# A hybrid mLSTM/S5 layer on eight cores: own columns and query splits first, u stacked by DMAs, row matmuls behind the second key head

## The chip, the cores and the metric

The kernel runs on the eight cores of one Trainium2 chip, one program on all of them with other data. A core has TensorE (matmuls into PSUM), VectorE, ScalarE and GpSimd, and SyncE, whose queue issues nearly all DMAs. No core waits for another. The metric is the device time in microseconds of the slowest core.

## The reference, cut to what matters

One decoder layer over a prompt of 512 tokens and 8 single-token samples, width 1024, all in float32:

```python
h = rmsnorm(x, g_mix)
proj = h @ w_in + b_in          # -> q, k, v, o, gates ig/fg, u (512), gl
lf = log_sigmoid(fg)
hA, C, n, m = mlstm_mixer(q, k, v, ig, lf, C0, n0, m0)   # 4 heads of 256, causal, max-stabilised
yA = (sigmoid(o) * headnorm(hA)) @ w_a
yS, sr, si = s5_mixer(u, ...)   # 32 groups of 16 channels, each drives 64 complex states
yS = gelu(yS); yS = yS * sigmoid(yS @ w_glu + b_glu); yB = yS @ w_b
mix = (sigmoid(gA) * yA + sigmoid(gB) * yB) @ w_out
x = x + mix
x = x + (silu(rms(x) @ w_ff1) * (rms(x) @ w_ff3)) @ w_ff2
```

Outputs are the final normed tokens and the states of both branches.

## The kernel before, in words

**Tiling.** Each core owns 64 prompt tokens and one sample, T = 65 columns, and sees all 520 token slots, rolled so that its own come last: columns 0 to 447 are PAST, 448 to 512 the own ones, then the other seven samples. `hT` holds x and later h by feature (128 partitions x 8 x 520), `XG` x times the gain, `rb` the reciprocal norms of all columns on all partitions.

**Weights.** They stream as 140 units of 512 KB (128x1024), loaded by SyncE in one fixed order into a ring of six slots at first; the load of a unit waits until the unit that had the slot is used (`unit_used`). Units 0 to 3 are for u, 4 to 11 for the queries, 12 to 19 for the keys, 20 to 27 for the output gate. A whole unit is used as float32 (4 matmuls). A split unit is first rounded by ScalarE to a high part (`ahead` in its program, `act.copy`, L540) and VectorE subtracts (`low`, L843); three products then replace the float32 one (L1189). Of the query units the second, fourth and eighth are split, of the key units all but the first and fifth. The rows that multiply them are split alike (`HH`/`HL` for own h, `RH`/`RL` for the others), in the same two steps. Each engine works its program strictly in order, and semaphores tie them.

**The start.** Squares on ScalarE, sums on TensorE, then `rb` (Sqrt on ScalarE, reciprocal on VectorE). TensorE computes u for 513 columns, one unit after another, into two pairs of PSUM banks; the product of unit c + 2 waits for u c to be taken. VectorE's `take_u` (L872 to L879) scales by `rb`, adds the bias and writes `uP` (past columns, masked) and `uO` (own columns). Then u is stacked by its position in a step of four tokens: `U4` has partitions 32j to 32j + 31 for position j, so that one matmul makes four steps at once. ScalarE copies positions 2 and 3 (L575, 32 copies), GpSimd 0 and 1 (L808, 32), VectorE the own columns (L879, 16). VectorE also computes the eight full h products (L901), the gate rows, their cumulative sums and maxima (4 partitions x 512, L910 to L935).

**GpSimd** prepares the S5 branch: powers of the complex decay, from an Exp and two Sin of ScalarE (L559 to L561), then the table of input blocks `BP` (L789 to L792), then its U4 copies, then it waits for the states and scans them.

**Queries and keys.** `dense((0, 1), own_h)` makes the own queries from units 4 to 11. Behind them TensorE does the row matmuls: columns made of the gate rows (L1255 to L1259), the transposes of the queries (L1205), the rows spread over the partitions (L1269, L1270), and the products with b_k (L1277). The key units follow, two to a head, each head's result evicted by VectorE and ScalarE (`take_gs`), turned (`turn_g`) and evicted again (`take_g`). Then come the block table's transposes (L1313), the states' inputs (L1327, from `U4`), the scores (L1336), the output gate, and the rest of the layer.

Of the kernel before, what the change touches and what calls it, by code (L numbers as in the profile page):

```python
# [22 lines left out]
ALU = mybir.AluOpType  # L23
# [3 lines left out]
P = 128  # L27
D = 1024
# [12 lines left out]
CT = 4  # L41
# [140 lines left out]
def build(nc, wst, xt, xtok, col_p, row_p, b_v, bias_gates, g_fin, wg, wk_part, wv_part, bz, cz, c_own, c_part, x_own,  # L182
          y_o, cp_o, cs_o, ns_o, m_o, s5_o):
    ctx = ExitStack()
    with ctx:
# [137 lines left out]
        uP = sb("u_before", [P, CT, PAST])  # L323
# [24 lines left out]
        def bank(b, w=T, n=4):  # L348
# [14 lines left out]
        e_ready, u_ready, u4_pool, u4_act, q_ready, qbk_done = (sem(n) for n in (  # L363
            "e_ready", "u_ready", "u4_pool", "u4_act", "q_ready", "qbk_done"))
# [100 lines left out]
        def _(sp):  # L465
# [27 lines left out]
            for n in range(N_Q, N_GB):  # L493
                load(n)
# [32 lines left out]
        def _(act):  # L527
# [38 lines left out]

            act.wait_ge(h_ready, KC)
            act.copy(HH[:], hT[:, :, PAST:PAST + T]).then_inc(high_ready, 1)


            def take_steps(c):
                act.wait_ge(u_ready, c + 1)
                for j in (2, 3):
                    for q in range(4):
                        last = act.copy(U4[32 * j:32 * j + 32, 4 * c + q, 0:NB], uP[32 * q:32 * q + 32, c, j:PAST:STEP])  # L575
                        if j == 3 and q == 3:
                            last.then_inc(u4_act, 1)
                        else:
                            own.add(last)
            take_steps(0)  # L580
            take_steps(1)
            ahead(N_Q + 4)
            take_steps(2)
# [4 lines left out]
            take_steps(3)  # L588
# [20 lines left out]
            for h in range(H):  # L609
                if h + 1 < H:  # L610
                    take_gs(h + 1)
                if h == H - 1:
                    for n in range(8):
# [106 lines left out]
        def _(pool):  # L720
# [83 lines left out]
            for c in range(CT):  # L804
                pool.wait_ge(u_ready, c + 1)
                for j in (0, 1):
                    for q in range(4):
                        last = pool.tensor_copy(U4[32 * j:32 * j + 32, 4 * c + q, 0:NB], uP[32 * q:32 * q + 32, c, j:PAST:STEP])  # L808
                        if j == 1 and q == 3:
                            last.then_inc(u4_pool, 1)  # L810
                            pool.wait_ge(u4_pool, c + 1)
                        else:
                            own.do(last)
# [15 lines left out]
        def _(dve):  # L829
# [21 lines left out]
            for k in range(KC):  # L851
# [9 lines left out]
                if k % 2 == 1:  # L861
                    dve.wait_ge(sq_ready, k + 1)
                    a, b = (xsq[:, SLOTS * i:SLOTS * i + SLOTS] for i in (k - 1, k))
                    tt(a, a, b, ALU.add).then_inc(sq2_ready, 1)
            dve.wait_ge(roots, 1)
            dve.reciprocal(rb[:], rb[:]).then_inc(rb_ready, 1)
            dve.wait_ge(rb_ready, 1)

            def take_u(c):
# [4 lines left out]
                own.add(stt(uP[:, c, :], u_raw[:, 0:PAST], cv("b_u")[:, c:c + 1], cv("valid"), ALU.add, ALU.mult))  # L874
                own.do(ts(uO[:, c, :], u_raw[:, PAST:], cv("b_u")[:, c:c + 1], None, ALU.add))
                if c == 0:
                    dve.wait_ge(zero_ready, 1)
                for q in range(4):
                    last = dve.tensor_copy(U4[96:128, 4 * c + q, NB:NX], uO[32 * q:32 * q + 32, c, :])  # L879
                    if q < 3:  # L880
                        own.add(last)
                    else:
                        last.then_inc(u_ready, 1)
# [18 lines left out]
            dve.wait_ge(s5_pool, 2)  # L902
            dve.reciprocal(t[8], t[8]).then_inc(s5_dve, 1)
# [9 lines left out]
            own.do(dve.tensor_tensor_scan(cum[:], on4, lfm[:], 0.0, ALU.mult, ALU.add))  # L913
            own.add(tt(av[:], ig[:, 0:SEQ], cum[:], ALU.subtract))
# [7 lines left out]
            dve.wait_ge(high_ready, H_OWN_PARTS)  # L922
            low(HL[:], hT[:, :, PAST:PAST + T], HH[:]).then_inc(low_ready, 1)
            ahead(N_Q + 2)
            take_u(2)
            ahead(N_Q + 4)
# [9 lines left out]
            take_u(3)  # L936
# [9 lines left out]
            dve.wait_ge(const_ready, 1)  # L946
            for i in range(SC):
                last = ts(norm[:, i, :], ones[:], norm_col[:, i:i + 1], None, ALU.mult)
# [5 lines left out]
            dve.wait_ge(smalls_done, 1)  # L954
            own.add(dve.tensor_copy(wi_col[:], ps[0:NS, 3, 320:321]))
# [733 lines left out]
```

## Time and profile before

| | us |
|---|---|
| median of 3 runs | 431.67 (431.01 to 432.02) |
| the profiled execution: span of the slowest core (6) | 434.9 |
| the profiled execution's own time | not recorded beside its span |
| spans of the eight cores | 420.9 to 434.9 |
| TensorE busy | 387.3 (89%) |
| VectorE busy | 254.4 (58%) |
| ScalarE busy | 189.4 (44%) |
| GpSimd busy | 169.7 (39%) |
| moved by DMA | 86.19 MB, mean 198 GB/s |

Times within the trace count from the start of core 6's span. A group in square brackets with an arrow is the idle time of the engine just before an instruction, and what ended it. PEclk is the clock that was granted to TensorE, in tenths of full speed, for each fortieth of the span (10.9 us).

### The profile page before, as it was taken

The numbers are of one execution on the slowest core, as the hardware profiler recorded it, in microseconds if no ns is written. First come the engines' busy times: TensorE is split into PE (matmuls) and PEld (weight loads), VectorE is DVE, ScalarE is ACT, GpSimd is POOL, SyncE is SP. The second block draws the span as 40 slices with busy tenths as digits, with TensorE's granted clock in tenths as the row PEclk, the third lists the DMA queues.
The fourth block names the chain that finished last, engine by engine and source line by source line (L and its number), as shares of the span: only waits on it lengthen the run. The fifth ranks groups of instructions, "written<-read, shape, count | busy, mean of one in ns | idle before, by whom it ended". The sixth has DMA issues, their size and how long they took to land.

```text
span 434.9 us, 4694 instructions; the slowest of 8 cores (420.9 to 434.9 us)
## 1 busy us (share of the span) xinstructions
PE 387.3 (89%) x1734; PEld 243.5 (56%) x1734; DVE 254.4 (58%) x321; ACT 189.4 (44%) x277; POOL 169.7 (39%) x230
## 2 busy tenths in 40 slices
PE   3999943569989999898899999899989999999994
PEld 0488711147578764774454768485534555555582
DVE  2358999834532048177036422735764687887985
ACT  3262704232554304143125405541436676676774
POOL 3338999981002999899899100000000000000000
PEclk9999967855999979989999999998788888888999
DMA  7941133610840008958994931969999999999400
GB/s 196 331 172 50 52 93 96 193 50 0 245 142 2 0 0 250 303 199 249 334 334 124 324 139 37 325 203 294 326 358 318 331 343 336 319 323 341 171 0 24
DMA packets 23186, 86.19 MB, mean 198 GB/s; under 512 B 2688, under 2 KB 2944, under 8 KB 22524
## 3 DMA queue, kind: packets, MB, share of 16 engines
q1 hardware_dynamic: 22588, 84.44, 60.0%
q0 software_dynamic: 288, 1.22, 0.7%
q10 hardware_dynamic: 288, 0.24, 0.3%
q8 instruction: 13, 0.21, 0.2%
q14 instruction: 9, 0.07, 0.0%
HBM read 84.41 MB, written 1.48 MB: 197 GB/s over the span
## 4 chain that ended last, share of the span: by engine, by line
PE 68%; DVE 16%; DMA 9%; ACT 4%; issue 2%; DVEq 0%; ACTq 0%; SPq 0%
PE ps L1189 29%; PE ps L1187 6%; DVE w_low L843 5%; DMA w<-wst 4%; PE ps L1363 4%; PE ps L1336 3%; DMA x_tokens<-xtok 3%; PE ps L1327 3%; PE ps L1225 2%; PE ps L1404 2%; PE ps L1238 2%; PE ps L1239 2%; PE ps L1382 2%; PE ps L1425 2%; DMA gate_weights<-wg 1%
## 5 line engine op out<-in xcount | busy, mean ns | idle before, releaser
L843 DVE TENSOR_TENSOR w_low<-w,w_high 128x1024 fp32r<-128x1024 f32 x105 | 145.7, 1404 | 72.2 <-ACT w_high L540 71.3
L540 ACT CAST w_high<-w 128x1024 fp32r<-128x1024 f32 x105 | 108.8, 1047 | 84.2 <-PE ps L1189 53.5
L1189 PE MATMUL ps<-w_high,rows_high 128*65 128x512 f32 (+1 forms) x124 | 54.9, 443 | 1.5 <-DVE w_low L843 1.5
L1189 PE MATMUL ps<-w_low,rows_high 128*65 128x512 f32 (+1 forms) x124 | 49.6, 400 | 0.0
L1189 PE MATMUL ps<-w_high,rows_low 128*65 128x512 f32 (+1 forms) x124 | 49.4, 398 | 0.0
L1189 PE MATMUL ps<-w_high,h_own_high 128*65 128x512 f32 x42 | 21.0, 501 | 24.6 <-DVE w_low L843 24.6
L426 POOL TENSOR_TENSOR tree_product<-s_states,abar_powers 128x896 f32<-128x896 f32 (+11 forms) x16 | 19.6, 1225 | 40.9 <-ACT s_states L620 39.7
L1189 PEld LDWEIGHTS ps<-w_high,rows_high 128*65 128x65 f32 x124 | 18.2, 147 | 16.9 <-DVE w_low L843 3.9
L1189 PEld LDWEIGHTS ps<-w_high,h_own_high 128*65 128x65 f32 x42 | 6.3, 150 | 35.0 <-DVE w_low L843 30.1
L1189 PEld LDWEIGHTS ps<-w_low,rows_high 128*65 128x65 f32 x124 | 18.1, 146 | 13.0 <-issue 3.5
L1189 PEld LDWEIGHTS ps<-w_high,rows_low 128*65 128x65 f32 x124 | 18.0, 145 | 11.4 <-issue 0.4
L430 POOL TENSOR_TENSOR s_states<-s_states,tree_product 128x896 f32<-128x896 f32 (+11 forms) x16 | 23.7, 1478 | 1.3
L1187 PE MATMUL ps<-w,h_features 128*65 128x512 f32 x44 | 24.0, 681 | 0.0
L429 POOL TENSOR_TENSOR tree_product<-tree_product,tree_cross 128x896 f32<-128x896 f32 (+11 forms) x20 | 20.9, 1044 | 1.6
L823 POOL DMA_DIRECT2D out_cp<-c_prompt x1 | 0.6, 559 | 52.3 <-DVE c_prompt L1088 52.3
L1238 PE MATMUL ps<-x_gained,w 128*128 128x257 f32 x64 | 20.2, 399 | 0.0
L1239 PE MATMUL ps<-x_gained,w 128*128 128x256 f32 x64 | 20.1, 397 | 0.0
L575 ACT COPY u_by_step<-u_before 32x112 f32<-32x112 f32 x32 | 12.4, 387 | 16.7 <-DVE u_by_step L879 16.0
L1189 PE MATMUL ps<-w_high,hidden_high 128*65 128x512 f32 x44 | 18.5, 421 | 0.2 <-DVE w_low L843 0.2
L1189 PE MATMUL ps<-w_high,hidden_low 128*65 128x512 f32 x44 | 18.3, 415 | 0.0
L1189 PE MATMUL ps<-w_low,hidden_high 128*65 128x512 f32 x44 | 18.2, 414 | 0.0
L1189 PE MATMUL ps<-w_high,h_own_low 128*65 128x512 f32 x42 | 18.2, 433 | 0.0
(347 smaller groups left out, 699.2 us busy)
## 6 DMA issues: line engine op xcount, KB each, us to landing
w<-wst SPq DMA_DIRECT2D x140, 512.0 KB, 14.1
x_tokens<-xtok SPq DMA_DIRECT2D x1, 2048.0 KB, 12.9
h_features<-xt SPq DMA_DIRECT2D x3, 520.0 KB, 9.7
c_own_sample<-c_own SPq DMA_DIRECT2D x1, 1024.0 KB, 16.0
v_part_weights<-wv_part SPq DMA_DIRECT2D x1, 1024.0 KB, 9.9
c_part_samples<-c_part SPq DMA_DIRECT2D x1, 1024.0 KB, 10.6
out_cs<-c_part_samples POOLq DMA_DIRECT2D x1, 1024.0 KB, 8.7
h_features<-xt SPq DMA_DIRECT2D x2, 260.0 KB, 5.1
```

Of the source, the lines that this page charges most:

```text
L426: own.add(tt(prod, frm, a_re, ALU.mult))
L429: own.do(tt(prod, prod, cross, ALU.add))
L430: own.do(tt(to, to, prod, ALU.add))
L540: act.copy(WH[i % HIGHS][:], W[SLOT[n]][:]).then_inc(hi_ready, 1)
L843: return tt(to, whole, high.bitcast(F32), ALU.subtract)
L1187: return mm(out, rows[2], w[:, cols], start=start, stop=stop)
L1189: last = mm(out, rows[r], w[part][:, cols], start=start and t == 0, stop=stop and t == 2)
L1238: mm(ps[:, 4 + c % 2, 0:U_HALF], w[:, P * k:P * k + P], XG[:, k, 0:U_HALF], start=k == 0, stop=k == KC - 1)
L1239: last = mm(ps[:, 6 + c % 2, 0:PAST + T - U_HALF], w[:, P * k:P * k + P], XG[:, k, U_HALF:PAST + T], start=k == 0, stop=k == KC - 1)
L1327: last = mm(bank((2, 7)[q % 2], NX, 2)[:, c, :], TT[:, q, c, :], U4[:, q, :], start=True, stop=True)
L1336: mm(out, hT[:, k, P * i:P * i + P], G[:, k, :, 0:OWN], start=k == 0, stop=False)
L1363: last = mm(ps[:, 4 + k // 2 % 2, 256 * (k % 2):256 * (k % 2) + 256], XT[:, i, P * k:P * k + P], E[:, i, :], start=i == 0, stop=i == SC - 1)
```

## The change

- ScalarE does the Exp and the two Sin ahead of the roots, and loads the root's table with a dummy activation. The roots of the own columns come ahead of those of the past ones.
- VectorE inverts `rb` for the own columns, forms own h (all eight feature tiles in one product) and, after the reciprocal of the rest, the low part of own h, all ahead of the first u. Each split of a query weight unit is placed earlier in VectorE's and ScalarE's programs.
- The third u is taken behind the cumulative sums instead of behind the maxima, the fourth ahead of the last row instructions.
- The products that give h for the past columns and the other samples move behind the last query unit's split.
- `uP` is laid out by position in the step. No engine copies into `U4`; SyncE issues 20 DMAs behind each u (16 of 32x112, 4 of 32x65), 80 in all, in its one queue ahead of the load of the seventh query unit. The load of the query unit that waits for u c stands ahead of the DMAs of u c.
- TensorE's queries wait for own h alone. The row matmuls (`smalls`) move behind the second key head, and VectorE's evictions of them (`take_smalls`) ahead of its second `take_g`. The states' inputs wait for the DMAs; the scores wait for h.

```diff
@@ layout, SyncE @@
-        uP = sb("u_before", [P, CT, PAST])
+        uP = sb("u_before", [P, CT, STEP, NB])
...
-            for n in range(N_Q, N_GB):
+            for n in range(N_Q, N_Q + RING - CT):
+                load(n)
+            for c in range(CT):
+                load(N_Q + RING - CT + c)
+                sp.wait_ge(u_ready, c + 1)
+                for j in range(STEP):
+                    for q in range(4):
+                        sp.dma_start(U4[32 * j:32 * j + 32, 4 * c + q, 0:NB], uP[32 * q:32 * q + 32, c, j, :]).then_inc(steps_in, 16)
+                for q in range(4):
+                    sp.dma_start(U4[96:128, 4 * c + q, NB:NX], uO[32 * q:32 * q + 32, c, :]).then_inc(steps_in, 16)
+            for n in range(N_Q + RING, N_GB):
                 load(n)
@@ ScalarE @@
-            act.wait_ge(const_ready, 1)
-            act.wait_ge(ms_done, 1)
-            own.add(af(rb[:, 0:PAST], ps[:, 0, 0:PAST], ACT.Sqrt, bias=eps, scale=1.0 / D))
-            af(rb[:, PAST:SLOTS], ps[:, 1, 0:SLOTS - PAST], ACT.Sqrt, bias=eps, scale=1.0 / D).then_inc(roots, 1)
 
             act.wait_ge(s5_pool, 1)
             af(s5t[1][:], s5t[1][:], ACT.Exp).then_inc(s5_act, 1)
+            act.wait_ge(const_ready, 1)
             af(s5t[4][:], s5t[2][:], ACT.Sin).then_inc(s5_act, 1)
             af(s5t[5][:], s5t[3][:], ACT.Sin, bias=half_pi, scale=-1.0).then_inc(s5_act, 1)
+            own.add(af(sc[:, 0:1], eps, ACT.Sqrt))
+
+            act.wait_ge(ms_done, 1)
+            af(rb[:, PAST:SLOTS], ps[:, 1, 0:SLOTS - PAST], ACT.Sqrt, bias=eps, scale=1.0 / D).then_inc(roots_own, 1)
+            af(rb[:, 0:PAST], ps[:, 0, 0:PAST], ACT.Sqrt, bias=eps, scale=1.0 / D).then_inc(roots, 1)
+            act.wait_ge(h_own_ready, 1)
+            act.copy(HH[:], hT[:, :, PAST:PAST + T]).then_inc(high_ready, 1)
+            ahead(N_Q + 2)
...
-            act.wait_ge(h_ready, KC)
-            act.copy(HH[:], hT[:, :, PAST:PAST + T]).then_inc(high_ready, 1)
-            def take_steps(c):
...
-            take_steps(0)
-            take_steps(1)
-            ahead(N_Q + 4)
-            take_steps(2)
+            ahead(N_Q + KC)
 
             act.wait_ge(rows_raw, 1)
             own.add(af(wk[:], gv[:], ACT.Exp, bias=one4[:, 2:3]))
             af(r24[:], r24[:], ACT.Exp).then_inc(rows_exp, 1)
-            take_steps(3)
@@ GpSimd: its 32 copies into U4 go @@
@@ VectorE @@
+            dve.wait_ge(s5_pool, 2)
+            dve.reciprocal(t[8], t[8]).then_inc(s5_dve, 1)
+            dve.wait_ge(roots_own, 1)
+            own.do(dve.reciprocal(rb[:, PAST:SLOTS], rb[:, PAST:SLOTS]))
+            own_cols = slice(PAST, PAST + T)
+            tt(hT[:, :, own_cols], XG[:, :, own_cols], bc(rb[:, own_cols], 1, [P, KC, T]), ALU.mult).then_inc(h_own_ready, 1)
             dve.wait_ge(roots, 1)
-            dve.reciprocal(rb[:], rb[:]).then_inc(rb_ready, 1)
+            dve.reciprocal(rb[:, 0:PAST], rb[:, 0:PAST]).then_inc(rb_ready, 1)
+            dve.wait_ge(high_ready, H_OWN_PARTS)
+            low(HL[:], hT[:, :, own_cols], HH[:]).then_inc(low_ready, 1)
...
+            ahead(N_Q + 2)
             take_u(1)
 
-            for k in range(KC):
-                tt(hT[:, k, :], XG[:, k, :], rb[:], ALU.mult).then_inc(h_ready, 1)
...
             own.do(dve.tensor_tensor_scan(cum[:], on4, lfm[:], 0.0, ALU.mult, ALU.add))
+            take_u(2)
+            ahead(N_Q + 4)
...
-            ahead(N_Q + 2)
-            take_u(2)
-            ahead(N_Q + 4)
+            take_u(3)
...
-            take_u(3)
+            ahead(N_Q + KC)
+            for k in range(KC):
+                tt(hT[:, k, 0:PAST], XG[:, k, 0:PAST], rb[:, 0:PAST], ALU.mult).then_inc(h_ready, 1)
+            others = slice(PAST + T, SLOTS)
+            tt(hT[:, :, others], XG[:, :, others], bc(rb[:, others], 1, [P, KC, NS - 1]), ALU.mult).then_inc(h_ready, 1)
             dve.wait_ge(rows_exp, 1)
...
             for h in range(H):
                 if h + 1 < H:
                     take_gs(h + 1)
+                if h == 1:
+                    take_smalls()
                 take_g(h)
@@ TensorE @@
-            pe.wait_ge(h_ready, KC)
+            pe.wait_ge(h_own_ready, 1)
             dense((0, 1), own_h, parts=H_OWN_PARTS)
...
                 if h:
                     turn_g(h - 1)
+                if h == 1:
+                    smalls()
...
-            pe.wait_ge(u4_pool, CT)
-            pe.wait_ge(u4_act, CT)
+            pe.wait_ge(steps_in, 16 * 5 * PAIRS)
```

## Rows read from the trace of the kernel before

**Rows 1.** The page: granted clock by slice, and two groups of part 5.
```profile
PEclk9999967855999979989999999998788888888999
...
L843 DVE TENSOR_TENSOR w_low<-w,w_high 128x1024 fp32r<-128x1024 f32 x105 | 145.7, 1404 | 72.2 <-ACT w_high L540 71.3
L540 ACT CAST w_high<-w 128x1024 fp32r<-128x1024 f32 x105 | 108.8, 1047 | 84.2 <-PE ps L1189 53.5
```

**Rows 2.** TensorE in order of time: start us, us, what, idle before.
```profile
53.08 1.98 PE L1187 MATMUL ps<-w,h_features 128*65 128x512 f32 x4
61.34 0.69 PE L1189 MATMUL ps<-w_high,h_own_high 128*65 128x512 f32 x1 [6.28 <-DVE w_low L843]
...
72.78 0.69 PE L1189 MATMUL ps<-w_high,h_own_high 128*65 128x512 f32 x1 [6.63 <-DVE w_low L843]
...
90.91 0.69 PE L1189 MATMUL ps<-w_high,h_own_high 128*65 128x512 f32 x1 [8.79 <-DVE w_low L843]
...
93.67 0.59 PE L1255 MATMUL ps<-column_params,a_row 4*128 4x4 f32 x2
...
98.15 1.13 PE L1205 MATMUL ps<-column_params,q_tokens 65*128 65x65 f32 x8
...
102.81 1.89 PE L1277 MATMUL ps<-q,column_params 128*1 128x65 f32 x16
104.64 3.68 PE L1187 MATMUL ps<-w,q 128*65 128x512 f32 x4
```

**Rows 3.** VectorE in order of time.
```profile
24.75 3.40 DVE L866 RECIPROCAL rstd_all<-rstd_all 128x520 f32<-128x520 f32 x1 [9.20 <-ACT rstd_all L556]
...
39.35 0.88 DVE L879 COPY u_by_step<-u_own 32x65 f32<-32x65 f32 x4
40.26 5.22 DVE L901 TENSOR_TENSOR h_features<-x_gained,rstd_all 128x520 f32<-128x520 f32 x8
...
52.34 2.27 DVE L919 TENSOR_TENSOR g_row<-g_row,log_f_valid 4x512 f32<-4x512 f32 x1
...
76.42 0.15 DVE L930 TENSOR_TENSOR sample_rows<-log_f,row_params 4x8 f32<-4x8 f32 x1
...
76.67 4.29 DVE L932 TENSOR_TENSOR m_out<-sample_rows,ig 4x8 f32<-4x8 f32 x1
...
93.77 0.69 DVE L944 COPY q_tokens<-ps 65x512 f32<-65x512 f32 x1 [1.59 <-PE ps L1189]
...
99.32 0.76 DVE L952 SCALAR_TENSOR_TENSOR q<-ps,b_q_scaled 128x260 f32<-128x260 f32 x2 [4.08 <-PE ps L1205]
```

**Rows 4.** GpSimd in order of time.
```profile
28.05 0.52 POOL L731 TENSOR_TENSOR abar_powers<-s_setup,s_setup 128x16 f32<-128x16 f32 x2 [13.13 <-ACT s_setup L561]
...
52.06 2.02 POOL L789 TENSOR_TENSOR bbar_tmp<-b_blocks,s_setup 128x1024 f32<-128x1024 f32 x1
...
76.42 4.51 POOL L792 TENSOR_TENSOR bbar_powers<-bbar_tmp,bbar_tmp 128x2048 f32<-128x2048 f32 x1
```

**Rows 5.** By stretch: us, then PE, PEld, DVE, ACT, POOL busy, clock, DMA.
```profile
39.30:52.00 12.70, 12.70 (x58) 11.06 (x57) 12.33 (x25) 6.12 (x16) 11.16 (x20) 0.96 0.21 75
52.00:81.00 29.00, 16.09 (x35) 6.38 (x34) 28.63 (x22) 7.08 (x13) 28.49 (x12) 0.75 0.34 103
104.60:120.20 15.60, 15.60 (x69) 8.01 (x69) 9.88 (x15) 6.46 (x10) 0.00 (x0) 0.86 0.63 183
```

**Rows 6.** ScalarE in order of time.
```profile
22.57 1.28 ACT L555 ACT_TABLE_LOAD   x1 [7.76 <-PE ps L1221]
...
27.68 0.29 ACT L561 ACTIVATE s_setup<-s_setup,consts 128x16 f32<-128x16 f32 x1
```

**Rows 7.** SyncE's queue: row_params' issue, then two weight loads and their landing.
```profile
4.75 0.81 SPq L486 DMA_DIRECT2D row_params<-row_p  x1
...
L479 SPq DMA_DIRECT2D w<-wst x2: 328/328/328, 55.1 to 64.2; - x2
...
DMA to landing us min/median/max: 3.5/3.8/4.2
```

More of the change, by code:

```diff
@@ L802, in _ @@
             pool.wait_ge(bp_ready, 1)
[L804 to L813, printed above, removed]
             pool.wait_ge(xs_dve, PAIRS // 2)
@@ L873, in take_u @@
                 own.do(tt(u_raw[:, U_HALF:], ps[:, 6 + c % 2, 0:PAST + T - U_HALF], rb[:, U_HALF:PAST + T], ALU.mult))
[L874 to L883, printed above, removed]
+                by_step = [x.rearrange("p (b j) -> p j b", j=STEP) for x in (u_raw[:, 0:PAST], cv("valid"))]
+                own.add(stt(uP[:, c], by_step[0], cv("b_u")[:, c:c + 1], by_step[1], ALU.add, ALU.mult))
+                ts(uO[:, c, :], u_raw[:, PAST:], cv("b_u")[:, c:c + 1], None, ALU.add).then_inc(u_ready, 1)
             dve.wait_ge(col_in, 32)
@@ L946, in _ @@
             dve.wait_ge(const_ready, 1)
+            dve.wait_ge(h_ready, KC + 1)
             for i in range(SC):
@@ L1247, in _ @@
             pe.wait_ge(rcol_ready, 1)
-            pe.wait_ge(h_ready, KC)
+            pe.wait_ge(h_own_ready, 1)
             dense((0, 1), own_h, parts=H_OWN_PARTS)
-            pe.wait_ge(rows_ready, 1)
             pe.wait_ge(gates_raw, 1)
             pe.wait_ge(u_ready, CT)
-            for i in range(SC):
-                mm(ps[:, 3, 280 + 4 * i:284 + 4 * i], av[:, P * i:P * i + P], ident[0:H, 0:H], start=True, stop=True)
-                mm(ps[:, 3, 296 + i:297 + i], wk[:, P * i:P * i + P], rv("mine")[:, 0:1], start=True, stop=True)
-            mm(ps[:, 3, 300:312], ones[0:H, :], dg[:], start=True, stop=True)
-            mm(ps[:, 3, 312:320], rv("mine"), r24[:, 0:NS], start=True, stop=True)
-            mm(ps[0:NS, 3, 320:321], r24[:, NS:2 * NS], rv("mine")[:, 0:1], start=True, stop=True)
             pe.wait_ge(qs_dve, 1)
@@ L1265, in _ @@
             last.then_inc(qt_done, 1)
-            for h in range(H):
-                sel = rv("sel")[:, P * h:P * h + P]
-                mm(ps[:, 6, OWN * h:OWN * h + OWN], sel, nrow[:], start=True, stop=True)
-                last = mm(ps[:, 6, 256 + OWN * h:256 + OWN * h + OWN], sel, mrow[:], start=True, stop=True)
-            last.then_inc(smalls_done, 1)
             pe.wait_ge(q_ready, 2)
@@ L1278, in _, with smalls @@
             last.then_inc(qbk_done, 1)
+            def smalls():
+                pe.wait_ge(rows_ready, 1)
+                for i in range(SC):
+                    mm(ps[:, 3, 280 + 4 * i:284 + 4 * i], av[:, P * i:P * i + P], ident[0:H, 0:H], start=True, stop=True)
+                    mm(ps[:, 3, 296 + i:297 + i], wk[:, P * i:P * i + P], rv("mine")[:, 0:1], start=True, stop=True)
+                mm(ps[:, 3, 300:312], ones[0:H, :], dg[:], start=True, stop=True)
+                mm(ps[:, 3, 312:320], rv("mine"), r24[:, 0:NS], start=True, stop=True)
+                mm(ps[0:NS, 3, 320:321], r24[:, NS:2 * NS], rv("mine")[:, 0:1], start=True, stop=True)
+                for h in range(H):
+                    sel = rv("sel")[:, P * h:P * h + P]
+                    mm(ps[:, 6, OWN * h:OWN * h + OWN], sel, nrow[:], start=True, stop=True)
+                    last = mm(ps[:, 6, 256 + OWN * h:256 + OWN * h + OWN], sel, mrow[:], start=True, stop=True)
+                last.then_inc(smalls_done, 1)
             def turn_g(h):
@@ L1330, in _ @@
             pe.wait_ge(qbk_ready, 1)
+            pe.wait_ge(h_ready, KC + 1)
             pe.wait_ge(g_dve, H)
```

40 lines of the change are left out of this document (16 added, 24 removed).

## The prediction

> **What bounds the kernel now.** I read the views in this order. First the page [rows 1]: the low digits of PEclk lie in slices 6 to 10 (54 to 109 us), so TensorE, which is the bound nearly everywhere else, is held up there. Then TensorE in order of time [rows 2]: the products of the query weights stop three times, for 6.28, 6.63 and 8.79 us, each time for the low part of a split weight unit on VectorE, and 41 us pass between their start (53.08) and the first row matmul (93.67). The row matmuls and the eight transposes of the queries take until the b_k products (102.81), and the key units start at 104.64. What is won ahead of 104.64 is worth having.
>
> Third, VectorE in order of time [rows 3], for why the low parts are late. At 52.34 a 4x512 tensor_tensor takes 2.27 us; at 76.42 one on 4x8 takes 0.15 and the next, at 76.67, 4.29. GpSimd starts its table of input blocks at 52.06, and its longest instruction, 76.42 for 4.51 us, ends as the 4x8 one does [rows 4]. Grouped [rows 5]: in 39.3 to 52 us 25 instructions of VectorE take 12.33 us, 0.49 each; in 52 to 81 us 22 take 28.63, 1.30 each, beside 12 of GpSimd that take 28.49. They hand each other the memory. The Trainium skill says the same (SBUF — State Buffer, Who interferes with whom: a VectorE instruction with two SBUF inputs or in a two-port mode waits until a GpSimd instruction that reads SBUF is through). The trace agrees with 4.29 against 0.15 us. By this rule a phase of GpSimd that moves takes the stall along, against the hope that an earlier one frees VectorE. Last, ScalarE [rows 6] and SyncE's queue [rows 7].
>
> **The change, part by part.**
>
> *Exp and Sin ahead of the roots.* ScalarE's squares end 7.76 us before 22.57, at 14.8; then come table, roots, table, Exp, table, two Sin up to 27.97 [rows 6]. Put first, Exp and Sin need two activations of 0.22, one of 0.29 and one table load of 1.28 (squares and Exp share the table in force): about 2.1, so they end near 16.9, 11 us earlier, inside the idle 7.76. The roots' table load (1.28) is hidden there too. GpSimd's powers started at 28.05 on that Sin [rows 4]; they start near 17, and the heavy phase moves from 52 to 82 towards 41 to 71.
>
> *Own columns first.* The reciprocal of 72 of 520 columns (3.40 us for all [rows 3]: 0.5), one 128x520 product, high part and low part (some 0.7 each), the other reciprocal (2.9): done by 28 us, while VectorE waits for the first u's products. The eight h products, 5.22 us at 40.26, leave the front and come back behind the last split of the query weights. The first split is then ready near 36, ahead of 53.1: the stop of 6.28 goes. The second's weights leave SyncE behind 20 more DMAs, near 39.5, and land 3.5 us later, so its low part is ready near 53 and the stop of 6.63 goes too.
>
> *u stacked by DMAs.* Removed: 16 copies of VectorE (four take 0.88 us when free [rows 3]), 32 of ScalarE, and 32 of GpSimd, which stand behind its table and ahead of the long wait for the states, so that they cost nothing. Added: 80 DMAs on SyncE's queue, 20 behind each u, in line with the weights. None is in the trace. The nearest rows [rows 7]: a weight load of 128 rows holds the queue 0.33 us, row_params' of four rows 0.81. I take the weight load's 0.33, since these too have one short run to a partition, and 0.05 to the next: 0.38; the bounds are 0.33 and 0.81. So 20 cost 7.6 us (6.6 to 16.2). The first three batches start at about 31.4, 40 and 50 and end near 57. What is queued behind the fourth matters: the loads of query units 6 and 7, which went out at 55.1 and 64.2 [rows 7]. They now wait for the fourth u plus 7.6 us. Their landing (3.5 us, or 4.2 behind another) was covered before and isn't now.
>
> The Trainium skill, DMA: Bandwidth & Descriptors (Bandwidth), calls transfers under 64 KB dominated by their descriptors and asks for 1 MiB; no row here shows any of that size inside the chip's memory, and these have 8 to 14 KB. The queue rival below is what that would do here.
>
> *When is the fourth u ready?* VectorE is through the second u at about 39.4 (the 40.26 of [rows 3] less its four copies). From there it has the scans, the third u, the low part of the second split, eight row instructions and the fourth u: 22 instructions. At 0.49 each they need 11 us, but the fourth u's products end at 53.1 [rows 2] and its own four take 1.8, so 55 is the lower bound. At the 1.30 of GpSimd's phase [rows 5] they need 28.6: 68. If VectorE is stuck until the phase ends at 71 and its last instructions follow, 74, the upper bound. I take 67, by the nearest row, as the first two u halves read PSUM and weren't held (both rates contain them).
>
> *The sum, in the profile's times.* Fourth u 67; + 7.6: units 6 and 7 go out at 74.6 and 75.0; the second lands at 79.9 (4.2 and a little for the loads behind it); high part 1.05, low part 1.40 [rows 1]: 82.3. Then VectorE's eight h products on 448 columns (5.22 x 448 / 520 = 4.5), the samples' one and the diagonals (1.0), a key unit's low part (1.4) and its half of the queries (0.69): 89.9, against 94.46 before [rows 3], 4.6 earlier. TensorE's last query unit lies beside this. The transposes follow at once instead of at 98.15 (3.7 saved), and the b_k products no longer wait from 100.08, when the queries were ready, to 102.81 for the sel matmuls (2.7): 11.0 together, so the first key unit starts at 93.7, not 104.64. The row matmuls come back behind the second key head. They took 4.4 and 3.6, 8.0 us, with PEclk at 5 tenths. The key units ran at 0.86 in the mean [rows 5]; at full clock (2.4 instead of 1.2 GHz) the same 8.0 would be 4.0, so the bounds are 4.0 and 8.0, and I take 5.5, nearer the row of the key units. VectorE's evictions for them stand ahead of a head's: 0 to 1.5 us, taken as 0.3. Gain 11.0 - 5.8 = 5.2.
>
> The block table, the states, the scores, the output gate and the load of the x tokens follow that point in order on TensorE and SyncE, so I carry 5.2 to the end: 434.9 - 5.2 = 429.7 for this execution. Only its span is known, and that is 3.2 us above the runs' median of 431.67. The median goes to 426.5.
>
> **Rivals.**
>
> *VectorE less held.* Its list in 16 to 22 us instead of 28: fourth u at 55 to 61, 6 to 12 us better than the forecast at VectorE's end, of which SyncE's third batch (end near 57) leaves 6 to 10: 416.5 to 420.5. For it: 0.15 us instructions between GpSimd's in [rows 3]. Against: [rows 5]. Chance 0.17.
>
> *The queue becomes the bound (other side).* SyncE has issued the 80 DMAs and unit 6's load at 32.4 + 80 x. The forecast's gain is gone when unit 6 goes out 5.2 later, at 79.8: x = 0.59. At 0.65 it goes out at 84.4, 436; at 0.81 at 97.2, 449. For it: row_params' 0.81 with four rows. Against: 0.33 with 128. Chance 0.13.
>
> *Held to the end of GpSimd's phase.* Fourth u at 72 to 74: 431.5 to 433.5. For it: both engines' instructions in strict turns, GpSimd's long ones last. Chance 0.13.
>
> *The row matmuls stay at the low clock and VectorE's evictions delay a head.* 8.0 for 5.5 and 1.5 for 0.3: gain 1.5, 430.2. Chance 0.12.
>
> The forecast's own case, 423 to 429.5, has the other 0.45.
>
> **How the numbers follow.** About 0.2%, 0.9 us, is what a measurement of this kernel can tell from no change. Faster: 0.45 + 0.17 + 0.10 of the last rival = 0.72. Same: 0.02 of it, 0.04 of the held case and 0.01 of the queue, 0.07. Slower: 0.12 of the queue and 0.09 of the held case, 0.21. The range goes from the middle of the first rival, 418, to the start of the queue's, 435.
>
> **What would show it.** In the changed kernel: no stop over 1 us ahead of the first two splits of the query weights; one stop of TensorE, 10 to 16 us, ahead of unit 6, ended by a DMA; GpSimd's table from near 41; batches of 20 DMAs of 6 to 9 us; the fourth u near 67; the queries' transposes near 90; the first key unit near 94; row matmuls of 4 to 8 us behind the second head; the block table's transposes near 115, which were at 120.2. It is wrong if the small DMAs hold the queue over 0.5 us each, if the fourth u is over 6 us off 67, or if TensorE stops between the key units.

## The result: 443.36 us, slower by 2.5%

The changed kernel takes 443.36 us (median of 4 runs, 440.6 to 447.8) beside 431.85 for the kernel before (4 runs, 431.01 to 433.64): ratio 1.0254, 95% interval 1.0187 to 1.032. The forecast was 426.5, 418 to 435, and faster; it was wrong in sign and the time lies outside its range. The profiled execution took 440.6 us; its slowest core is 3, with a span of 438.8, and the rows of the changed kernel below are of that core. Executions that are disturbed on one die (a lower granted clock there and a longer time) occur with every kernel here, among them the 447.8 and the profiled one of the kernel before; the ratios and the times of the variants below leave them out, and without them the two kernels took 442.63 and 431.67.

The page of the changed kernel, its clock and ScalarE's group, against [rows 1]:

```profile
PEclk9999987566879996999999999998888999999999
...
L551 ACT CAST w_high<-w 128x1024 fp32r<-128x1024 f32 x105 | 108.5, 1048 | 133.5 <-DMA w<-wst 83.6
```

ScalarE's roundings used to wait for TensorE (84.2 us idle, 53.5 of it for `ps`); now they stand idle for 133.5 us, 83.6 of it for weights. That is the first hint: the loads are late. TensorE in order of time, against [rows 2]:

```profile
61.83 0.69 PE L1183 MATMUL ps<-w_high,h_own_high 128*65 128x512 f32 x1 [4.09 <-DVE w_low L832]
77.35 3.67 PE L1181 MATMUL ps<-w,h_features 128*65 128x512 f32 x4 [10.65 <-DMA w<-wst]
92.09 3.68 PE L1181 MATMUL ps<-w,h_features 128*65 128x512 f32 x4 [11.06 <-DMA w<-wst]
...
102.82 1.10 PE L1199 MATMUL ps<-column_params,q_tokens 65*128 65x65 f32 x8 [5.14 <-DVE q_tokens L933]
...
106.60 3.38 PE L1181 MATMUL ps<-w,q 128*65 128x512 f32 x4
...
114.56 0.38 PE L1263 MATMUL ps<-column_params,a_row 4*128 4x4 f32 x2
...
130.64 1.04 PE L1309 MATMUL ps<-column_params,bbar_powers 128*128 128x128 f32 x8
```

The three stops of before (6.28, 6.63, 8.79, all for a low part) have become 4.09 for a low part and 10.65 and 11.06 for a weight load, and one of 5.14 for the copy of the queries. The first key unit starts 2.0 us later than before (106.60 against 104.64), and from there to the block table's transposes it takes 24.0 us, where it took 15.6. Who keeps the loads? SyncE's queue in order of time, against [rows 7]:

```profile
32.35 9.88 SPq L501 DMA_DIRECT2D u_by_step<-u_before  x16
42.27 2.43 SPq L503 DMA_DIRECT2D u_by_step<-u_own  x4
...
60.67 10.07 SPq L501 DMA_DIRECT2D u_by_step<-u_before  x16
70.80 2.65 SPq L503 DMA_DIRECT2D u_by_step<-u_own  x4
73.50 0.56 SPq L480 DMA_DIRECT2D w<-wst  x1
74.10 10.23 SPq L501 DMA_DIRECT2D u_by_step<-u_before  x16
84.38 2.43 SPq L503 DMA_DIRECT2D u_by_step<-u_own  x4
86.85 43.81 SPq L480 DMA_DIRECT2D w<-wst  x16
```

A batch of 16 and 4 holds the queue from 32.35 to 44.70, 0.617 us for each DMA, not 0.38. The load at 73.50, of the sixth query unit, is the one that the stop of 10.65 waits for; those from 86.85 are the seventh and eighth query units, for which TensorE stands the other 11.06. VectorE in order of time, against [rows 3], and GpSimd's table, against [rows 4]:

```profile
27.77 0.63 DVE L832 TENSOR_TENSOR h_own_low<-h_features,h_own_high 128x520 fp32r<-128x520 f32 x1
...
51.87 4.45 DVE L900 TENSOR_TENSOR_SCAN cum_f<-ones,log_f_valid 4x512 f32<-4x512 f32 x1
...
60.57 1.21 DVE L832 TENSOR_TENSOR w_low<-w,w_high 128x1024 fp32r<-128x1024 f32 x1
...
73.25 0.24 DVE L873 TENSOR_SCALAR u_own<-u_scaled,column_params 128x65 f32<-128x65 f32 x1
...
94.81 1.23 DVE L832 TENSOR_TENSOR w_low<-w,w_high 128x1024 fp32r<-128x1024 f32 x1 [20.34 <-ACT w_high L551]
95.95 4.37 DVE L923 TENSOR_TENSOR h_features<-x_gained,rstd_all 128x448 f32<-128x448 f32 x8
```
```profile
34.98 2.29 POOL L788 TENSOR_TENSOR bbar_tmp<-b_blocks,s_setup 128x1024 f32<-128x1024 f32 x1
...
60.67 5.49 POOL L791 TENSOR_TENSOR bbar_powers<-bbar_tmp,bbar_tmp 128x2048 f32<-128x2048 f32 x1
```

The low part of own h is done at 28.4, the table runs from 35 to 66 (52 to 81 before), and the fourth u (`u_own` at 73.25) comes behind its end. VectorE then stands idle 20.34 us for a rounded weight.

### The profile page after: what moved, and what is told of

It reads as the page before. It is cut to its first block, busy times and chain, and to the rows that moved or that the text cites. A ratio compares the mean times of both kernels' runs of the same rounds, so it can differ in the third digit from the quotient of the medians.

```text
span 438.8 us, 4695 instructions; the slowest of 8 cores (429.2 to 438.8 us)
## 1 busy us (share of the span) xinstructions
PE 377.0 (86%) x1734; PEld 233.9 (53%) x1734; DVE 251.6 (57%) x308; ACT 175.3 (40%) x245; POOL 151.2 (34%) x198
## 4 chain that ended last, share of the span: by engine, by line
PE 40%; DVE 8%; ACT 2%; DMA 2%; issue 2%; DVEq 0%; ACTq 0%
PE ps L1183 22%; PE ps L1181 5%; DVE w_low L832 4%; PE ps L1379 3%; DMA w<-wst 2%; PE ps L1401 2%; PE ps L1422 2%; ACT w_high L551 2%; PE ps L1463 1%; PE ps L1474 1%; PE ps L1386 1%; PE ps L1416 1%; PE ps L1449 1%; DVE hidden_tokens L1145 1%; PE ps L1199 1%
## 5 line engine op out<-in xcount | busy, mean ns | idle before, releaser
L832 DVE TENSOR_TENSOR w_low<-w,w_high 128x1024 fp32r<-128x1024 f32 x105 | 140.5, 1363 | 77.1 <-ACT w_high L551 76.1
L551 ACT CAST w_high<-w 128x1024 fp32r<-128x1024 f32 x105 | 108.5, 1048 | 133.5 <-DMA w<-wst 83.6
L1183 PE MATMUL ps<-w_high,rows_high 128*65 128x512 f32 (+1 forms) x124 | 53.2, 429 | 1.8 <-DVE w_low L832 1.8
L427 POOL TENSOR_TENSOR tree_product<-s_states,abar_powers 128x896 f32<-128x896 f32 (+11 forms) x16 | 19.7, 1231 | 83.0 <-ACT s_states L619 81.8
L1183 PE MATMUL ps<-w_low,rows_high 128*65 128x512 f32 (+1 forms) x124 | 47.7, 385 | 0.0
L1183 PE MATMUL ps<-w_high,rows_low 128*65 128x512 f32 (+1 forms) x124 | 47.4, 382 | 0.0
L1181 PE MATMUL ps<-w,h_features 128*65 128x512 f32 x44 | 26.5, 732 | 21.7 <-DMA w<-wst 21.7
L1181 PEld LDWEIGHTS ps<-w,h_features 128*65 128x65 f32 x44 | 6.8, 164 | 34.4 <-DMA w<-wst 24.3
L1183 PEld LDWEIGHTS ps<-w_low,rows_high 128*65 128x65 f32 x124 | 17.2, 139 | 11.8 <-issue 4.1
L1233 PE MATMUL ps<-x_gained,w 128*128 128x256 f32 x64 | 19.1, 380 | 0.0
L1219 PE MATMUL ps<-x_gained,gate_weights 128*36 128x512 f32 x16 | 10.5, 776 | 8.3 <-DMA gate_weights<-wg 8.3
L1183 PE MATMUL ps<-w_high,hidden_low 128*65 128x512 f32 x44 | 17.3, 393 | 0.0
## 6 DMA issues: line engine op xcount, KB each, us to landing
w<-wst SPq DMA_DIRECT2D x140, 512.0 KB, 15.6
```

The source lines that it names most:

```text
L427: own.add(tt(prod, frm, a_re, ALU.mult))
L551: act.copy(WH[i % HIGHS][:], W[SLOT[n]][:]).then_inc(hi_ready, 1)
L832: return tt(to, whole, high.bitcast(F32), ALU.subtract)
L1181: return mm(out, rows[2], w[:, cols], start=start, stop=stop)
L1183: last = mm(out, rows[r], w[part][:, cols], start=start and t == 0, stop=stop and t == 2)
L1219: mm(ps[0:36, 2, :], WG[:, k, :], XG[:, k, 0:SEQ], start=k == 0, stop=k == KC - 1)
```

## Experiments

Theory: the loss is SyncE's queue, 0.617 us for each of 80 small DMAs, which stand ahead of weight loads that TensorE needs. Rivals: the DMAs cost the same wherever they stand; a late fourth u alone does it; the moved row matmuls do it.

**Loads first.** The same 80 DMAs, but needed loads go ahead of them.

```diff
-            for c in range(CT):
-                load(N_Q + RING - CT + c)
-                (batch c)
-            for n in range(N_Q + RING, N_GB): load(n)
+            load(N_Q + 2); stack(0)
+            load(N_Q + 3); stack(1)
+            (loads N_Q + 4 to N_Q + 7); stack(2)
+            (loads N_KT to N_KT + 3); stack(3)
+            (the rest)
```

> The changed kernel with the same 80 small DMAs, but SyncE's order is: load of query unit 3 (third), batch 0, unit 4, batch 1, then the loads of the last four query units, batch 2, the first four key units, batch 3, the rest. Theory (the small DMAs cost 0.62 us of the queue each and the loads of the last two query units stand behind all 80): those two are issued near 58 to 59 us instead of 86.9 and 87.3, TensorE's two stops of 10.65 and 11.06 us go or shrink to under 3 us, the first key unit starts at about 88 to 92 us (106.6 in the changed kernel), and the time falls by 14 to 18 us, to 425 to 430, below the kernel before. Rival (VectorE, held by GpSimd until 74 us, is what sets the pace, and the queue only lies beside it): the last split's low part is still late and the time falls by under 6 us, to 437 or more.

Measured: 420.49 us (419.53 to 420.76), ratio 0.9757, 0.9736 to 0.9778. 22 us come back (from 442.63), and the kernel is faster than before. That is more than the 14 to 18 us that I expected. SyncE's queue and TensorE's stops on its slowest core:

```profile
57.48 3.11 SPq L480 DMA_DIRECT2D w<-wst  x4
60.63 11.05 SPq L500 DMA_DIRECT2D u_by_step<-u_before  x16
71.73 2.49 SPq L502 DMA_DIRECT2D u_by_step<-u_own  x4
```
```profile
63.22 7.37 PE L1190 MATMUL ps<-w,h_features 128*65 128x512 f32 x12 [5.67 <-DMA w<-wst]
75.03 0.69 PE L1192 MATMUL ps<-w_high,h_own_high 128*65 128x512 f32 x1 [4.44 <-DVE w_low L841]
```

Batches cost what they did (11.05 and 2.49 here) and the fourth u is as late (72.9), so neither the DMAs as such nor the fourth u alone is the loss: it is what stands behind them in the queue. A stop of 5.67 for a weight load is left, where I expected less than 3: the loads from 57.48 still stand behind two batches.

**Copies back.** The DMAs go; ScalarE, GpSimd and VectorE copy u again.

```diff
-                (80 dma_start of SyncE)
+                act.copy / pool.tensor_copy(U4[32 * j:32 * j + 32, 4 * c + q, 0:NB], uP[32 * q:32 * q + 32, c, j, :])
+                dve.tensor_copy(U4[96:128, 4 * c + q, NB:NX], uO[32 * q:32 * q + 32, c, :])
```

> The changed kernel with the DMAs undone: ScalarE, GpSimd and VectorE copy u into the step layout again, all else stays. Theory (queue): the loads of the last query units go out when their slots are free, near 54 to 56 us; the time is 422 to 429. VectorE's 16 copies come back inside GpSimd's phase, and cost it 1 to 8 us. Rival (the move of the row matmuls, or VectorE being held, is what made the kernel slower): 436 to 444, as changed.

Measured: 427.6 us, ratio 0.9927, 0.991 to 0.9945. The rest of the change is worth under 1% with the copies. VectorE's own copies stand in GpSimd's phase, and a u unit of TensorE waits for them. On core 6:

```profile
49.32 7.58 DVE L893 COPY u_by_step<-u_own 32x65 f32<-32x65 f32 x4
```
```profile
57.05 1.20 PE L1256 MATMUL ps<-x_gained,w 128*128 128x257 f32 x2 [12.40 <-DVE u_by_step L893]
```

The same four copies took 0.88 us free [rows 3]. With good order in the queue the DMAs are better than the copies, by 7 us.

**Merged.** 20 DMAs, each of 32 partitions and four runs, for all four u, behind the fourth and ahead of the last query loads.

```diff
+                for j in range(STEP):
+                    for q in range(4):
+                        sp.dma_start(by_c[32 * j:32 * j + 32, q, :, 0:NB], uP[32 * q:32 * q + 32, :, j, :])
```

> The changed kernel with 20 DMAs instead of 80, each for one position and one block of 32 partitions and all four u at once (32 partitions x 4 runs of 112), issued at the place of the last batch, behind the fourth u and ahead of the last two query units' loads. Same bytes and same runs. If the queue's price is per DMA (0.62 us), the 20 take 12.3 us, the two loads go out near 82 to 86 us as the fourth u comes near 70 to 73.5, and the time is 436 to 442, about as changed. If it is per run or per byte, 20 take 40 to 49 us, the loads go out near 115 to 120, and the time is 460 or more.

Measured: 440.2 us, ratio 1.0215, 1.0173 to 1.0257. SyncE's queue and TensorE's stop:

```profile
72.95 10.38 SPq L501 DMA_DIRECT2D u_by_step<-u_before  x16
...
85.95 43.98 SPq L480 DMA_DIRECT2D w<-wst  x16
```
```profile
95.13 3.37 PE L1184 MATMUL ps<-w,h_features 128*65 128x512 f32 x4 [34.38 <-DMA w<-wst]
```

With four times the bytes a DMA holds the queue 0.65 us, hardly more. And a quarter of the DMAs in the wrong place costs nearly as much as all: what counts is when the loads behind the batch go out, at 85.95 here and 86.85 in the changed kernel.

**The price by itself.** No part of the layer is computed and all outputs are zeros; series of DMAs are issued one after another.

```diff
+            for i in range(16):
+                sp.dma_start(dst[32:64, i, 0:112], src[0:32, 0, 0:112]).then_inc(done, 16)
+            (then same partitions; 128 rows; 28 wide; 4 runs; from HBM; 512 KB; one at a time; ScalarE; GpSimd)
```

> No layer is computed (all outputs are zeros); SyncE issues groups of back-to-back DMAs and waits for each group: 16 of 32x112 from one block of partitions to another, 16 within a block, 16 of 128x112, 16 of 32x28, 4 of 32x4x112, all SBUF to SBUF; 16 of 32x112 and 16 of 128x112 from HBM; 8 weight loads of 512 KB; 4 of 32x112 one at a time; then 16 of 32x112 from ScalarE's queue and 16 from GpSimd's. Theory (a fixed price for each DMA issued behind another): 0.55 to 0.65 us in every SyncE group whatever the size, 0.33 for those issued one at a time. Rival 1 (per descriptor run): 128x112 costs up to four times 32x112. Rival 2 (SBUF as the source is dear): the HBM groups cost 0.33 to 0.4 each and the SBUF groups 0.6.

Measured on core 7, SyncE's queue: 32x112, the same within its partitions, 128x112, 32x28, 32x4x112, then from HBM 32x112 and 128x112, and 512 KB of weights:

```profile
6.91 9.86 SPq L223 DMA_DIRECT2D dst<-src  x16
17.97 9.78 SPq L227 DMA_DIRECT2D dst<-src  x16
28.96 9.95 SPq L231 DMA_DIRECT2D dst<-src  x16
40.25 9.83 SPq L235 DMA_DIRECT2D dst<-src  x16
51.25 2.56 SPq L239 DMA_DIRECT2D dst<-src  x4
55.23 7.76 SPq L243 DMA_DIRECT2D dst<-wst  x16
64.26 7.44 SPq L247 DMA_DIRECT2D dst<-wst  x16
79.79 4.74 SPq L251 DMA_DIRECT2D big<-wst  x8
```

And four of 32x112, each issued only when the one before it had landed (ns, min/median/max):

```profile
L255 SPq DMA_DIRECT2D dst<-src x4: 507/520/567, 97.2 to 102.5; - x4
```

A DMA from SBUF to SBUF holds the queue 0.61 to 0.64 us whether it moves 3.5 or 56 KB; one of 14 or 56 KB from HBM 0.47 to 0.49, a weight load among others 0.59. ScalarE's queue took 0.62 each, GpSimd 0.50. Two of my expectations failed: the series from HBM cost less than 0.55, so the source counts for something (the second rival, in part), and a small DMA issued alone cost 0.52, not 0.33. So it is not only the place in a line that makes such a DMA dear. The Trainium skill (DMA: Bandwidth & Descriptors, Bandwidth) says transfers under 64 KB are mostly descriptor cost. The trace has one price from 3.5 to 56 KB, as that would have it, but it shows only how long the issue takes, and a weight load of 512 KB takes about as long (0.59).

**GpSimd issues.** The 80 DMAs go behind GpSimd's table, where it idled 81.8 us; SyncE's program is that of before.

```diff
+                        pool.dma_start(U4[32 * j:32 * j + 32, 4 * c + q, 0:NB], uP[32 * q:32 * q + 32, c, j, :]).then_inc(steps_in, 16)
```

> The changed kernel whole, but its 80 DMAs of u are issued by GpSimd after its power table, where it waited 82 us for nothing to do; SyncE's queue holds weight loads only, as in the kernel before. If the loss was SyncE's queue and nothing else: SyncE is back in its 43 us of loads from the first unit on, TensorE has no stop on a weight DMA, the fourth u stays near 73, the first key unit starts near 85 to 88 (106.6 changed, 87.9 with the loads first), GpSimd issues from 66 for 80 x 0.5 = 40 us, so to about 106, ahead of the block products (near 118), and the time is 416 to 421. If moving u by DMA costs the other engines something wherever it is issued: 425 or more. If GpSimd's issuing slows VectorE as its table does, the eight h products (4.4 us) take 8 to 12, and the time is near 427.

Measured: 420.6 us, ratio 0.9724, 0.9653 to 0.9795, as good as the loads first. On core 6 GpSimd's first and last of eight series, and TensorE:

```profile
70.19 8.06 POOL L797 DMA_DIRECT2D u_by_step<-u_before  x16 [0.31 <-POOL c_blocks L790]
...
107.94 1.96 POOL L799 DMA_DIRECT2D u_by_step<-u_own  x4
```
```profile
75.52 0.69 PE L1180 MATMUL ps<-w_high,h_own_high 128*65 128x512 f32 x1 [12.85 <-DVE w_low L829]
```

No stop of TensorE on a weight load is left ahead of the key units; the one of 12.85 is VectorE's program, held to 74. So the queue was the 22 us, and VectorE is the next bound. The h products beside the issuing took 4.35 us, not 8: it does not hold VectorE. It has a cost at another place: the states' inputs wait 2.12 us for the last of these DMAs, at 114.47.

**Exp and Sin late.** The loads first, with ScalarE's Exp and Sin behind the roots.

```diff
             act.copy(HH[:], hT[:, :, PAST:PAST + T]).then_inc(high_ready, 1)
+            (wait for s5_pool; Exp, Sin, Sin)
             ahead(N_Q + 2)
```

> The variant with the loads ahead of the DMA batches (420.49 us), with ScalarE's Exp and the two Sin behind the roots and own h's high part again, so that GpSimd's table of input blocks begins near 48 instead of 35. Theory of the prediction (the stall goes wherever GpSimd's phase goes): VectorE's list up to the fourth u is freer before 48 and held from 48 to 78; the fourth u comes within 2 us of its 73 us, and the time stays within 1.5 us. Rival (the earlier phase is what holds the scans and the third and fourth u): the fourth u at 62 to 66 and 3 to 6 us less. Other side (the last rows and the h products would now be held): 2 to 5 us more.

Measured: 425.8 us, ratio 0.9875, 0.9787 to 0.9963: 5 us worse than the loads first, and their intervals don't meet. VectorE's h products on core 6:

```profile
71.91 12.48 DVE L933 TENSOR_TENSOR h_features<-x_gained,rstd_all 128x448 f32<-128x448 f32 x8
```

They took 4.36 with the loads first. The fourth u came at 60.8, 12 us earlier, as the first rival had it, but the later phase holds the h products instead, and the first key unit starts 2.8 us later (90.68 against 87.88): the expectation's "other side".

**h in front.** The loads first, with the past columns' h products back behind the second u.

```diff
             take_u(1)
+            for k in range(KC):
+                tt(hT[:, k, 0:PAST], XG[:, k, 0:PAST], rb[:, 0:PAST], ALU.mult).then_inc(h_ready, 1)
+            (and the other samples')
```

> The kernel with the loads first, but with the eight h products of past columns back in VectorE's front, behind the second u, that is inside GpSimd's table phase (35 to 66). If VectorE and GpSimd only hand the memory to each other, the products cost 10 to 12 us there (12.5 in the run with Exp and Sin late, 4.4 in the free), but as much of the work behind them leaves the phase and becomes cheap: the fourth u comes 4 to 5 us later (77), nothing stands behind the last split (4.9 us saved), the first key unit stays within 2 us of 88 and the time at 419 to 422. If moving the products back behind the queries was worth their time as such: first key unit near 93, time 424 to 426. If the third u is held so long that TensorE stops ahead of the third u's follower and the second pair of queries: 426 or more.

Measured: 431.7 us, ratio 1.0005, 0.9957 to 1.0053: the whole gain is gone. VectorE and TensorE on core 7:

```profile
43.21 16.74 DVE L901 TENSOR_TENSOR h_features<-x_gained,rstd_all 128x448 f32<-128x448 f32 x8
59.87 4.50 DVE L903 TENSOR_TENSOR h_features<-x_gained,rstd_all 128x56 f32<-128x56 f32 x1
```
```profile
64.50 3.64 PE L1190 MATMUL ps<-w,h_features 128*65 128x512 f32 x4 [13.07 <-DVE rstd_columns L905]
```

I had expected 10 to 12 us and no loss. Each product took 2.09 us instead of 0.55, and the 128x56 one 4.50 instead of 0.20. The eight stand beside seven instructions of GpSimd (1.42 to 3.87 us), and the 128x56 one beside its 4.75 at 59.55: an instruction pays about one instruction of GpSimd whatever its own size. The fourth u did move only 5.9 us (done at 78.8), but the queries' start moved 13 (64.50 against 51.16), since TensorE waits ahead of them for VectorE's copy of the norms out of PSUM (`rstd_columns`, 0.15 us), which stands behind the products. Later it stops 11.67 us more for the copy of the queries, behind a key unit whose weights stood behind the third batch. The time is the one of the last case of that expectation (426 or more), though by this wait and not by the third u's. The Trainium skill (SBUF — State Buffer, Who interferes with whom) says that the engine that comes second waits for the other's whole instruction; the trace agrees, 4.50 against 0.20 us.

**Table late.** The loads first, and GpSimd's table waits for h.

```diff
             pool.wait_ge(ms_done, 1)
+            pool.wait_ge(h_ready, KC + 1)
```

> The kernel with the loads first, but GpSimd's table of input blocks waits for the h products, so that VectorE's 24 instructions between the second and the fourth u run beside an idle GpSimd. If what an instruction costs there is GpSimd's turn, the scans and the fourth u are done near 52 to 55 instead of 73, the last query split near 68 (its loads go out at 57.5 and land by 65), the h products by 73, and the first key unit starts near 79 instead of 88. The table (31 us) then lies beside the key units, whose VectorE instructions (21 in 24 us, six of them low parts of a split) are held in their place: by 1 to 2 us each where TensorE waits for one. If that costs less than the 9 us gained, the block table's transposes come at 103 to 110 (112 with the loads first) and the time is 412 to 419; if it costs as much or more, TensorE shows stops of 1 to 3 us between the key units, the transposes wait for the table, and the time is 421 to 428.

Measured: 431.9 us beside 437.0 of the kernel before on that chip, ratio 0.9876, 0.9857 to 0.9895: 1.2% worse than the loads first, by ratios. VectorE and TensorE on core 7:

```profile
57.74 0.24 DVE L883 TENSOR_SCALAR u_own<-u_scaled,column_params 128x65 f32<-128x65 f32 x1
...
83.04 1.57 DVE L842 TENSOR_TENSOR w_low<-w,w_high 128x1024 fp32r<-128x1024 f32 x1 [5.89 <-ACT w_high L560]
84.53 0.68 DVE L943 COPY q_tokens<-ps 65x512 f32<-65x512 f32 x1
...
99.44 4.97 DVE L842 TENSOR_TENSOR w_low<-w,w_high 128x1024 fp32r<-128x1024 f32 x1
```
```profile
85.47 1.10 PE L1209 MATMUL ps<-column_params,q_tokens 65*128 65x65 f32 x8 [13.15 <-DVE q_tokens L943]
```

The first half came true: with GpSimd idle, the fourth u is done at 58.0, 15 us earlier. The expected key start of 79 did not (91.6). The copy of the queries stands in VectorE's program behind the low part of the first split key unit, whose weights were issued at 75.31, behind the third batch. So the queue takes the gain back at another place, and the table then holds low parts of the keys (4.97 for 1.2 us). That is the second case of the expectation (as much lost as gained, 421 to 428), though TensorE's stops between the key units are small (0.90).

**The row matmuls.** First alone, moved in the kernel before:

```diff
+                if h == 1:
+                    smalls()
```

> The kernel before with one part of the change alone: the row matmuls and their evictions behind the second key head. By its trace the transposes start 3.7 us earlier and the b_k products 2.7 us earlier, and the matmuls cost 6.4 us behind the head and about 2 us of lower clock, plus VectorE's 1.5: 1 to 3 us slower. Rival (they keep the low clock and displace waits for weights): 2 to 4 us faster.

Measured: 434.0 us, ratio 1.0065, 1.0028 to 1.0102. The move alone loses 0.65%, 2.8 us, as expected (1 to 3). Its first key unit starts at 98.41 on core 6, 6.2 earlier than before, and the block table's transposes at 121.19, 1.0 later.

Then back at the old places, with the loads first, and the same with GpSimd's DMAs:

```diff
-                if h == 1:
-                    smalls()
+            (row matmuls ahead of the queries' transposes, sel matmuls behind them; dg ahead of the h products)
```

> The variant with the loads ahead of the DMA batches (420.49 us), and besides the row matmuls at their old places (columns ahead of the queries' transposes, spread rows behind them), with VectorE's diagonals ahead of its eight h products. In that variant TensorE stands idle for 6.24 us ahead of the transposes and pays 6.4 us of row matmuls plus about 2 us of lower clock behind the second head. Theory (the move of the row matmuls fills nothing and empties a stretch that VectorE holds anyway): the columns' 4.4 us lie inside the idle stretch, the spread rows cost 2.8 to 3.6 us of which 0.86 lie in another idle stretch; 4 to 7 us less, 413.5 to 416.5. Rival (behind the second head they replace stalls of the key units for weights): no change within 1 us, 419.5 to 421.5.

> The same with the row matmuls back at their old places. By the local gain seen with the loads first (block-table transposes 106 in place of 112), the transposes start near 103 to 106 and the end is 2 to 6 us below the run beside it, 412 to 417; the blocks of u must then be there by about 118. If the slowest core is set by something else than this chain, as the pair with the loads first suggested (their medians within 0.6 us), the two are within 1 us.

Measured: 419.9 us, ratio 0.9732, 0.9598 to 0.9866, and 419.1, ratio 0.9725, 0.967 to 0.978. Neither can be told from its partner (420.5, 420.6); the 4 to 7 us and the 2 to 6 us that I expected did not come. By stretch, from the first key unit to the block table's transposes on core 6, the loads first and then the rows back (PE, PEld, DVE, ACT, POOL busy, clock, DMA):

```profile
87.88:112.06 24.18, 24.18 (x107) 14.99 (x107) 11.30 (x21) 7.05 (x11) 0.00 (x0) 0.72 0.54 176
```
```profile
89.93:105.74 15.81, 14.91 (x69) 7.70 (x69) 10.29 (x20) 6.25 (x10) 0.00 (x0) 0.92 0.86 254
```

The moved matmuls (38 in the trace, 107 against 69) lengthen the stretch by 8.4 us, in which the granted clock is 0.72 and not 0.92, and give back 2.1 ahead of it (87.88 against 89.93): 6.3 us lost on this core, and core 6 does end 6.7 us earlier (411.8 against 418.5). But the time is that of the slowest of eight, and another core (1, whose queries started at 59.67, where they started at 50.64 with the loads first) has 415.9 there. The mean over the cores of all those runs fell from 412.8 to 410.4.

**h later.** The loads first and the rows back, with the h products spread behind the queries and the first head.

```diff
+            whole_h(range(0, 3))        # behind qbk
+            (the other five and the norms behind the first take_g)
```

> rows_back, and besides VectorE's eight h products and the spread norms behind the queries (three tiles ahead of the first head's eviction, the rest behind its second). Theory (VectorE's 4.4 + 0.2 us of h products stand between the last query unit and the queries' eviction): up to 4 us less than rows_back, but the columns' 4.4 us of matmuls then stand alone in that stretch, so 1 to 3 us less. Rival (the same products delay the key units' low parts by as much): no change.

Measured: 419.8 us, ratio 0.9743, 0.9605 to 0.9882, with the first key unit at 88.86 (89.93 for its partner): no gain.

## Why the prediction was wrong, step by step

- *Exp and Sin ahead, own columns first.* Right: own h's low part is done at 28.4 (28), the phase moved, and earlier than I had it (35 to 66; I said 41 to 71). The first stop of 6.28 is gone. The second is 4.09 instead of nothing: its weights had landed and were being rounded at 49.5, but the low part stands behind the scans (4.45 us for the one at 51.87) and the third u in VectorE's program. It began at 60.57 and was ready at 61.8, not 53.
- *The price of a small DMA* is the step that failed. I took 0.38 us by the lone weight load's 0.33 [rows 7]; it is 0.617, past the 0.59 where the queue rival takes the gain away. The prediction had that rival, priced it (436 at 0.65) and gave it 0.13. I chose the row by its 128 rows, but neither rows nor bytes set the price. The row was wrong in two ways: a weight load right behind other DMAs takes 0.56 to 0.65, and a DMA from SBUF to SBUF takes 0.52 even alone. The first could have been read ahead of the run, as the trace of the kernel before has two weight loads in line, 0.65 us each:

```profile
6.68 1.29 SPq L479 DMA_DIRECT2D w<-wst  x2
```

- The four batches then end at 44.7, 57.9, 73.45 and 86.8, not near 39, 47.6, 57 and 74.6.
- *One stop of 10 to 16 us by a DMA.* There are two, 10.65 and 11.06. I priced only the fourth batch as a cover for loads; the third, too, stands ahead of a query load, the one at 73.50, and with 12.7 us to a batch that load is late as well.
- *The third u near 50, the fourth at 67.* They came at 60.65 and 73.5. For the fourth the held case, with 72 to 74, was right: VectorE's list was held to the end of GpSimd's phase. The run with the table late shows what the hold costs the fourth u, 15 us (58.0 without it).
- *The seventh query unit's load* went out at 86.85 for 74.6, 12.2 late. In numbers that is 6.5 for the fourth u, 5.1 for its batch and 0.6 for the load ahead of it. But the 6.5 is not the fourth u's alone: the third batch, begun when the third u was done, kept the queue until 73.45, so that a fourth u at 67 would not have sent the load out any sooner. The rival's own line, 32.4 + 80 x, gives 81.8 for 0.617, 433.7 us; what lies between that and 86.85 it left out, mainly the loads between the batches (0.56 each) and 2.2 us of waiting for the third u.
- From the load on my sum was right within 0.7 us: transposes 12.9 late (102.82 for 89.9), first key unit 12.9 late (106.60 for 93.7), with 3.78 between them, as I had it (3.8).
- *The row matmuls, 5.5 us.* They took 6.4 themselves (114.56 to 121.01), inside my bounds, but the key units around them ran slower too, 2.0 us: 8.4 in all for the stretch, against my 5.8 (24.0 against 15.6, clock 0.73 against 0.86). The low clock's rival had 9.5 for this (8.0 and 1.5 for VectorE's evictions) and was nearer in its size, but not by its terms: the first sixteen of these matmuls ran at the full clock (0.36 us a pair, 0.56 before), the evictions held no head up, and it left out the slower neighbours.
- *Carried to the end.* The 12.9 us and the 2.6 that the stretch cost more than I had add up to 15.5 of the 16.1 between the forecast and 442.63. The block table's transposes are 10.4 us later than before (130.64 against 120.23), and the time 11.0.

Of the three signs of being wrong that the prediction gave, two came: the DMAs hold the queue over 0.5 us each, and the fourth u is 6.5 us off. TensorE did not stop between the key units.

What is shown: undoing only the order of the loads gives 22 us back; taking the DMAs out of SyncE's queue gives the same. Open is why the good variants have medians of 419.1 to 420.6 although their block table's transposes start at 103.3 to 112.1 on core 6. In their profiled executions the slowest core is 6, 1, 3, 1 or 0, so it is not one chain that sets them all; what makes a core the slowest was not tested.

## What to carry to other kernels

A queue that issues in order is an engine: count its entries by a price for each, not by bytes, and ask of each load what stands ahead of it. Small DMAs inside the chip's memory belong in a queue where nothing urgent stands behind them, or behind the loads that are needed next. Beside a long phase of GpSimd, VectorE pays by the number of its instructions rather than by their size, so keep what TensorE waits for out of it, however small.

## What the runs showed of the hardware that I had not expected

- One DMA from SBUF to SBUF holds SyncE's or ScalarE's queue 0.61 to 0.65 us in a series, from 3.5 to 56 KB (0.69 in the third batch of the loads first, 11.05 for 16), and 0.52 alone; GpSimd's issue takes 0.50, and VectorE's h products ran at their free 4.35 us beside it.
- A weight load takes 0.33 us of the queue alone but 0.56 to 0.65 behind other DMAs: the lone row misled.
- A VectorE instruction that GpSimd holds took about 1.5 to 5 us whatever its size: 4.50 for 128x56 (0.20 free), 2.09 for 128x448 (0.55 free), 5.00 for 4x512 at 61.70 in the changed kernel (0.7 free). Not all are held: in that phase the first instruction of a u, which reads PSUM and SBUF, kept its 0.43 us.
